# Attention of the 96-row heads: value products taken four key tiles at a time

## Chip, cores and metric

The kernel runs on one core of a Trainium2 chip. The metric is the device time of the whole program in microseconds (us), the median over several executions. One execution was also taken by the hardware profiler, and all rows below are from that one.

## What is computed

One inference step of a two-layer trunk on 2048 latent tokens and 128 context tokens. Each layer has four branches; the change touches only the attention of branch A, four heads whose queries and keys have 96 channels (64 plus a 32-channel rotary part) and whose values have 64. Heads of branch D (64 channels) run through the same code after them.

```python
def block_attention(q, k, v, scale):
    ...
        s = jnp.einsum('bqgrd,bkgd->bgrqk', qblk, k).astype(jnp.float32) * scale
        p = jax.nn.softmax(s, axis=-1).astype(v.dtype)
        return jnp.einsum('bgrqk,bkgd->bqgrd', p, v)
    ...

    q_a = mla_queries(a_q, prm['mla_q_norm_g'][l], prm['mla_w_uq'][l], prm['mla_q_head_g'][l], rope_a)
    k_a, v_a = mla_keys(ckv, a_r, prm['mla_w_ukv'][l], prm['mla_k_head_g'][l], rope_a)
    if latent:
        k_c, v_c = mla_keys(ctx[0], ctx[1], prm['mla_w_ukv'][l], prm['mla_k_head_g'][l], None)
        k_a = jnp.concatenate([k_c, k_a], axis=1)
        v_a = jnp.concatenate([v_c, v_a], axis=1)
    o_a = block_attention(q_a, k_a, v_a, MLA_QK ** -0.5).reshape(b, L, MLA_W) * jax.nn.silu(a_g)
```

## The kernel before

The program runs its phases one after the other, twice (once for each layer): channels, gates, heads, scan, attention, output. `attention_phase` walks over 16 blocks of queries, B = 0 to 15: eight heads, two blocks of 1024 queries each. B = 0 to 7 belong to the four 96-row heads, B = 8 to 15 to the four 64-row heads. Each block has 17 key tiles of 128 keys, numbered u (or v) = 0 to 16.

The softmax is done in two passes. The first pass finds the maximum of each query's scores, one block ahead of its use. TensorE's `fill(B + 1, r)` writes 1024 unrefined scores for each of 128 queries into the one PSUM tile `p1` (two matmuls, L1902; for r = 0 eight short ones, L1890), and VectorE's `reduce(B + 1, r)` takes their maximum (L2105, L2102). There is a single `p1`, so `fill(r)` waits for `reduce(r - 1)` on the semaphore `red_done`, and the wait sits on the fill's weight load. After the 17th reduction `maxima` folds the maxima together, `max_row` (L1931) turns them into a row, and ScalarE writes the row into the query tile (L2034).

The second pass is the attention itself. `scores(B, v)` is six matmuls (L1959 to L1961) into one of two PSUM tiles `ST`; it waits for the exponential of tile v - 2. ScalarE makes the exponentials (L2079) into five SBUF buffers `Pb`; a buffer is written again after both `pv` and `add` of five tiles before. `pv(B, v)` (L1973) is the value product, on 128 rows by 64 columns of the array, accumulated in `OT`; each call is four rows of the profile. VectorE's `add(B, v)` (L2149, for the first pair L2147) sums the probabilities into `acc`. The sum over the partitions comes later, in `denominators(B - 1)` (16 matmul rows with one column each, L1940), then `inverse` on VectorE and `turn` (four transposes, L1948), which turns the output.

Beside this, in blocks B = 2 to 5, the output weights of the next phase are prepared: `high` on ScalarE (L2067) and `low` on VectorE (L2155) at u = 6 and u = 9.

All engines take their instructions in the order in which the code emits them. TensorE's order in a block before: fill(u), scores(u), scores(u + 1), fill(u + 1), then pv(u - 2) and pv(u - 1), for u = 0, 2, 4 and so on; the denominators come after scores(3), the turn after scores(7); at the end pv(14), the maximum row, pv(15). pv(16) is taken in the next block after fill(1). That makes ten stretches of value products in a block (one of one tile, seven of two tiles, two of one tile). VectorE's order is reduce(u), add(u - 1), with `low` behind the add.

Of the kernel before, what the change touches and what calls it, by code (L numbers as in the profile page):

```python
# [29 lines left out]
DC = D // P  # L30
# [45 lines left out]
START = 1  # L76
# [41 lines left out]
def emit(ins, sem, eng, value):  # L118

    ins.then_inc(sem, 1)  # L120
    eng.wait_ge(sem, value + START)
# [1575 lines left out]
def attention_phase(nc, A, K, S, l, F, O, spare):  # L1697
# [7 lines left out]
    NKT = NLAT + 1  # L1705
# [5 lines left out]
    DVE_ADDS = list(range(1, NKT))  # L1711
# [4 lines left out]
    def is_mla(h):  # L1716
        return h < NMLA

    with ExitStack() as x:
# [27 lines left out]
        q = {n: s.sem(n) for n in names}  # L1747
# [4 lines left out]
        def loads(h, part):  # L1752
            return head_loads(l, h, part)
# [113 lines left out]
        def _(pe):  # L1867
# [83 lines left out]
            def scores(B, kt):  # L1951
                h, b = divmod(B, PER)
                par, unit = h % 2, B * NKT + kt
                ks = slice(kt * P, (kt + 1) * P)
                for half in range(2):
                    out = ST[unit % 2][:, half * 512:(half + 1) * 512]
                    qs = slice(b * QB + half * 512, b * QB + half * 512 + 512)
                    if is_mla(h):
                        pe.matmul(out, K1[par][0:RM, ks], Q1[par][0:RM, qs], start=True, stop=False)  # L1959
                        pe.matmul(out, K1[par][0:QK, ks], Q2[par][0:QK, qs], start=False, stop=False)  # L1960
                        mm = pe.matmul(out, K2[par][0:QK, ks], Q1[par][0:QK, qs], start=False, stop=True)  # L1961
                    else:
                        pe.matmul(out, K1[par][:, ks], Q1[par][:, qs], start=True, stop=False)
                        mm = pe.matmul(out, K2[par][:, ks], Q2[par][:, qs], start=False, stop=True)  # L1964
                mm.then_inc(q["st_done"], 1)
# [17 lines left out]
            for B in range(NSB):  # L1983
                h, b = divmod(B, PER)
                last = B == NSB - 1
                pe.wait_ge(q["mrow_ready"], B + 1 + START)
                if b == 0:
                    pe.wait_ge(q[f"v_loaded{h % 2}"], 16 * (h // 2 + 1) + START)
                if b == PER - 1 and not last:
                    for part in range(2):  # L1990
                        pe.wait_ge(K.qk_loaded[(h + 1) % 2][part], loads(h + 1, part))
                    if h + 1 in (NMLA, NMLA + 1):
                        pe.wait_ge(q["ones_set"], h + 2 - NMLA + START)
                for u in range(0, NKT, 2):
                    if not last:
                        fill(B + 1, u)
                    for v in range(u, min(u + 2, NKT)):
                        if B * NKT + v >= 2:

                            pe.wait_ge(q["exp_done"], B * NKT + v - 1 + START)  # L2000
                        scores(B, v)
                    if last and u == 4:
                        context_scores()
                    elif last and u == 12:
                        context_turn()
                    elif last and u == 16:
                        context_values()
                    if u == 2 and B:
                        denominators(B - 1)
                    if u == 6 and B:  # L2010
                        turn(B - 1)
                    if u < NKT - 1 and not last:
                        fill(B + 1, u + 1)
                    if u == 0 and B:

                        pv(B - 1, NKT - 1)
                    elif 0 < u < NKT - 1:
                        pv(B, u - 2)
                        pv(B, u - 1)
                pv(B, NKT - 3)  # L2020
                if not last:
                    max_row(B + 1)
                pv(B, NKT - 2)
# [72 lines left out]
        @block.vector  # L2096
        def _(dve):
            def reduce(B, r):
                dve.wait_ge(q["p1_done"], B * NKT + r + 1 + START)
                made = ST[1] if B == 0 and r % 2 else p1  # L2100
                if r == 0:
                    ins = dve.tensor_reduce(mx[:, :, WIDE], made[:, :].rearrange("p (t k) -> p t k", t=NT_Q), AX.X, ALU.max)  # L2102
                else:
                    t, w = divmod(r - 1, WIDE)
                    ins = dve.tensor_reduce(mx[:, t, w:w + 1], made[:, :], AX.X, ALU.max)  # L2105
                ins.then_inc(q["red_done"], 1)

            def maxima(B):
                dve.wait_ge(q["red_done"], (B + 1) * NKT + START)
                out = mtm[:, :, QK:RM] if is_mla(B // PER) else mtg[:, :, :]  # L2110
                if B == 0:
                    dve.wait_ge(q["zeroed"], 1 + START)
                dve.tensor_reduce(out, mx[:, :, :], AX.X, ALU.max, negate=True).then_inc(q["negm_ready"], 1)

            def inverse(B):

                dve.wait_ge(q["den_done"], B + 1 + START)
                if B:
                    dve.wait_ge(q["o_ready"], 8 * B + START)
                dve.reciprocal(rden[:, :], misc[:, 0:NT_Q]).then_inc(q["rden_ready"], 1)  # L2120

            def context_maxima():

                dve.wait_ge(q["c_s_done"], 1 + START)
                dve.tensor_reduce(cmx[:, :], p1[:, :].rearrange("p (h k) -> p h k", k=P), AX.X, ALU.max,
                                  negate=True).then_inc(q["c_mx_ready"], 1)

            def context_output():

                dve.wait_ge(q["c_e_ready"], NH + START)  # L2130
                emit(dve.reciprocal(csum[:, :], csum[:, :]), q["c_r_ready"], dve, 1)
                dve.wait_ge(q["c_pv_done"], 1 + START)
                dve.tensor_tensor(cO[:, :, :], p1[:, 0:NH * HD].rearrange("p (h d) -> p h d", d=HD),
                                  csum[:, :].unsqueeze(2).broadcast_to([P, NH, HD]), ALU.mult).then_inc(q["c_o_ready"], 1)

            def add(B, u):

                sums, k = acc[B % 2], DVE_ADDS.index(u)
                if k:
                    dve.wait_ge(q["acc_done"], B * NADD + k + START)  # L2140
                unit = B * NKT + u
                prob = Pb[unit % NPB]
                dve.wait_ge(q["exp_done"], unit + 1 + START)
                if u == 1:
                    if B >= 2:
                        dve.wait_ge(q["den_done"], B - 1 + START)
                    ins = dve.tensor_tensor(sums[:, :], Pb[(unit - 1) % NPB][:, :], prob[:, :], ALU.add)  # L2147
                else:
                    ins = dve.tensor_tensor(sums[:, :], sums[:, :], prob[:, :], ALU.add)  # L2149
                ins.then_inc(q["acc_done"], 1)  # L2150

            def low(c):

                dve.wait_ge(q["w_high"], c + 1 + START)
                dve.tensor_tensor(O.lo[:, c, :], O.raw[c % 2][:, :], O.hi[:, c, :].bitcast(F32), ALU.subtract).then_inc(q["w_low"], 1)  # L2155

            def halve_gains():

                dve.wait_ge(q["gains"], 48 + START)
                for t_, by in ((O.lg, 0.5), (O.lb, 0.5), (O.ng, 2.0)):  # L2160
                    dve.tensor_scalar(t_[:, :], t_[:, :], by, None, ALU.mult)

            for r in range(NKT):
                reduce(0, r)
            maxima(0)
            for B in range(NSB):
                h, b = divmod(B, PER)
                for u in range(NKT):
                    if B < NSB - 1:
                        reduce(B + 1, u)  # L2170
                        if u == NKT - 1:
                            maxima(B + 1)
                    if u - 1 in DVE_ADDS:
                        add(B, u - 1)
                    if B == NSB - 1 and u == 6:
                        context_maxima()
                    if u == 4 and B:
                        inverse(B - 1)
                    if 2 <= B < 2 + DC // 2 and u in (6, 9):
                        low(2 * (B - 2) + u // 9)  # L2180
                    if B == NSB - 1 and u == 16:
                        halve_gains()
                add(B, NKT - 1)
            inverse(NSB - 1)
            context_output()
# [355 lines left out]
```

## Time and profile before

| | us |
|---|---|
| median of 3 executions | 4058.41 (4056.80 to 4058.57) |
| profiled execution, its own time | 4057.69 |
| its span in the profile | 4055.7 |
| busy TensorE (matmuls) | 3644.3 (90%) |
| busy VectorE | 2897.1 (71%) |
| busy ScalarE | 1501.5 (37%) |
| mean granted TensorE clock | 0.938 of full |

In the rows, PE is TensorE's matmuls, PEld its weight loads, DVE VectorE, ACT ScalarE, POOL GpSimd. A row of the timeline has its start, its duration, the engine, the line of the code, the operation, the tiles (out<-in), the shape and how many instructions it merges; in brackets the idle time of the engine before it and what ended it. TensorE overlaps its matmuls and their ends are modelled, so starts are to be read, not ends.

### The profile page before, as it was taken

The numbers are of one execution on the slowest core, as the hardware profiler recorded it, in microseconds if no ns is written. First come the engines' busy times: TensorE is split into PE (matmuls) and PEld (weight loads), VectorE is DVE, ScalarE is ACT, GpSimd is POOL, SyncE is SP. The second block draws the span as 40 slices with busy tenths as digits, with TensorE's granted clock in tenths as the row PEclk, the third lists the DMA queues.
The fourth block names the chain that finished last, engine by engine and source line by source line (L and its number), as shares of the span: only waits on it lengthen the run. The fifth ranks groups of instructions, "written<-read, shape, count | busy, mean of one in ns | idle before, by whom it ended". The sixth has DMA issues, their size and how long they took to land. (4 is left out here: it accounts for less than half of the span.)

```text
span 4055.7 us, 51257 instructions
## 1 busy us (share of the span) xinstructions
PE 3644.3 (90%) x18304; PEld 2578.0 (64%) x18304; DVE 2897.1 (71%) x5006; ACT 1501.5 (37%) x3066; POOL 181.4 (4%) x263
## 2 busy tenths in 40 slices
PE   6798969948999999997969989696889999999899
PEld 1697858836565555555759968585556555554577
DVE  1453978858677778876745479687877777888676
ACT  0661104447244344451136411242833443444311
POOL 0000000000100000001100000000010000000010
PEclk8898989969899999998989989898879999999899
DMA  7554536650322222204435354465341202320243
GB/s 286 179 175 130 173 126 176 185 147 29 75 64 64 43 43 43 43 29 150 165 130 193 121 162 164 132 196 148 106 89 46 59 27 43 63 56 13 84 157 131
DMA packets 340870, 450.83 MB, mean 111 GB/s; under 512 B 134152, under 2 KB 272776, under 8 KB 323744
## 3 DMA queue, kind: packets, MB, share of 16 engines
q1 hardware_dynamic: 323424, 324.62, 25.6%
q0 software_dynamic: 17216, 123.22, 11.7%
q8 instruction: 136, 2.23, 0.2%
q14 instruction: 94, 0.77, 0.1%
HBM read 291.64 MB, written 156.10 MB: 110 GB/s over the span
## 5 line engine op out<-in xcount | busy, mean ns | idle before, releaser
L2079 ACT ACTIVATE attn_Pb<-attn_ST 128x1024 f32<-128x1024 f32 x544 | 547.4, 1027 | 874.8 <-PE attn_ST L1961 514.8
L2105 DVE TENSOR_REDUCE attn_mx<-attn_p 128x1 f32<-128x1024 f32 x496 | 607.5, 1225 | 267.5 <-PE attn_p L1902 260.4
L2149 DVE TENSOR_TENSOR attn_acc<-attn_acc,attn_Pb 128x1024 f32<-128x1024 f32 x480 | 584.2, 1217 | 29.9 <-ACT attn_Pb L2079 28.5
L1973 PE MATMUL attn_OT<-attn_Pb,attn_V 128*64 128x512 f32 x2176 | 549.2, 619 | 0.0
L546 PE MATMUL chan_b<-chan_hh,w_in_hi 128*128 128x256 f32 (+1 forms) x1152 | 328.9, 286 | 0.9 <-DVE w_in_lo L405 0.8
L547 PE MATMUL chan_b<-chan_hh,w_in_lo 128*128 128x256 f32 (+1 forms) x1152 | 326.0, 283 | 0.0
L548 PE MATMUL chan_b<-chan_hl,w_in_hi 128*128 128x256 f32 (+1 forms) x1152 | 326.0, 283 | 0.0
L865 DVE SCALAR_TENSOR_TENSOR gate_GY<-gate_win,gate_fw,gate_GY 128x1096 f32<-128x1096 f32 x240 | 311.5, 1366 | 0.4
L1973 PEld LDWEIGHTS attn_OT<-attn_Pb,attn_V 128*64 128x64 f32 x2176 | 130.0, 138 | 226.5 <-issue 193.3
L828 PE MATMUL gate_b<-w_in_hi,gate_ht 128*128 128x512 f32 x544 | 213.6, 393 | 34.9 <-DMA gate_ht<-scratch_HT 34.9
L546 PEld LDWEIGHTS chan_b<-chan_hh,w_in_hi 128*128 128x128 f32 x1152 | 222.4, 193 | 1.3 <-DVE w_in_lo L405 1.3
L547 PEld LDWEIGHTS chan_b<-chan_hh,w_in_lo 128*128 128x128 f32 x1152 | 222.5, 193 | 0.0
L548 PEld LDWEIGHTS chan_b<-chan_hl,w_in_hi 128*128 128x128 f32 x1152 | 222.2, 193 | 0.0
L2316 PE MATMUL out_pY<-ahead_hi,out_oTh 128*128 128x512 f32 x544 | 220.6, 405 | 0.0
L2318 PE MATMUL out_pY<-ahead_hi,out_oTl 128*128 128x512 f32 x544 | 215.5, 396 | 0.0
L1964 PE MATMUL attn_ST<-attn_Q,attn_K 128*128 128x512 f32 x544 | 214.3, 394 | 0.0
L2317 PE MATMUL out_pY<-ahead_lo,out_oTh 128*128 128x512 f32 x544 | 214.1, 394 | 0.0
L829 PE MATMUL gate_b<-w_in_lo,gate_ht 128*128 128x512 f32 x544 | 213.3, 392 | 0.0
L830 PE MATMUL gate_b<-w_in_hi,gate_ht 128*128 128x512 f32 x544 | 213.1, 392 | 0.0
L839 ACT ACTIVATE gate_TH<-gate_b 128x512 f32<-128x512 f32 x68 | 40.7, 599 | 347.4 <-PE gate_b L830 267.1
L1902 PE MATMUL attn_p<-first_K,first_Q 96*128 96x512 f32 (+1 forms) x352 | 149.7, 479 | 9.7 <-DVE attn_mx L2105 9.0
L1902 PE MATMUL attn_p<-attn_K,attn_Q 96*128 96x512 f32 (+1 forms) x512 | 152.5, 462 | 5.0 <-DVE attn_mx L2105 5.0
(366 smaller groups left out, 7239.3 us busy)
## 6 DMA issues: line engine op xcount, KB each, us to landing
gate_ht<-scratch_HT POOLq DMA_DIRECT2D x34, 1024.0 KB, 6.2
head_ht<-scratch_HT POOLq DMA_DIRECT2D x34, 1024.0 KB, 5.4
mod_w<-in_w_mod SPq DMA_DIRECT2D x16, 1536.0 KB, 12.0
scratch_HT<-chan_hh SPq DMA_DIRECT2D x34, 512.0 KB, 2.9
scratch_HT<-chan_hl SPq DMA_DIRECT2D x34, 512.0 KB, 4.0
scratch_G<-gate_GT SPq DMA_DIRECT2D x34, 512.0 KB, 3.4
out_G<-scratch_G SPq DMA_DIRECT2D x30, 512.0 KB, 4.9
scratch_QM<-head_QST SPq DMA_DIRECT2D x34, 384.0 KB, 3.4
```

Of the source, the lines that this page charges most:

```text
L546: pe.matmul(dst, hi[:, c, cols], H, start=(c == 0), stop=False)
L547: pe.matmul(dst, lo[:, c, cols], H, start=False, stop=False)
L548: mm = pe.matmul(dst, hi[:, c, cols], L, start=False, stop=(c == DC - 1))
L865: ins = dve.scalar_tensor_tensor(y, win[i][:, f, k:k + WIN], fw[:, f, k:k + 1], y, ALU.mult, ALU.add)
L1902: mm = pe.matmul(out[:, c * 512:(c + 1) * 512], qt, kt, start=True, stop=True)
L1964: mm = pe.matmul(out, K2[par][:, ks], Q2[par][:, qs], start=False, stop=True)
L1973: mm = pe.matmul(OT[o * HD:(o + 1) * HD, :], V[par][:, kt, :], Pb[unit % NPB][:, o * 512:(o + 1) * 512], start=(kt == 0), stop=(kt == NKT ...
L2079: act.activation(Pb[unit % NPB][:, :], ST[unit % 2][:, :], ACT.Exp).then_inc(q["exp_done"], 1)
L2105: ins = dve.tensor_reduce(mx[:, t, w:w + 1], made[:, :], AX.X, ALU.max)
L2149: ins = dve.tensor_tensor(sums[:, :], sums[:, :], prob[:, :], ALU.add)
L2316: pe.matmul(pY[par][:, cols], oTh[par][:, c, :], wh[:, c, cols], start=(c == 0), stop=False)
L2318: mm = pe.matmul(pY[par][:, cols], oTl[par][:, c, :], wh[:, c, cols], start=False, stop=(c == DC - 1))
```

## The change

In blocks of the 96-row heads (`is_mla(h)`, B = 0 to 7) TensorE gets an order of its own. One fill now stands ahead of each score tile (after it, for tiles 1 and 3). The value products are collected: pv(0 to 3) after scores(5), pv(4 to 7) after scores(9), pv(8 to 11) after scores(13), pv(12 to 14) after scores(16), then the maximum row and pv(15); pv(16) follows in the next block after scores(1), and fill(1) comes right behind it. The denominators follow fill(3), the turn follows scores(7). The stretches of value products are six in a block. VectorE's order is reduce(u) for each u as before, with the additions moved: reduce 6, add 5, (low), reduce 7, reduce 8, add 6, reduce 9, add 7, add 8, (low), and the same with every four tiles from u = 2 to 13; from u = 14 on reduce(u), add(u - 1) as before. The order of the 64-row heads is not changed; `low` is left out there, where it had no block to run in.

```diff
@@ attention_phase, TensorE @@
+                if is_mla(h):
+                    for v in range(NKT):
+                        if v != 3 and v != 1:
+                            fill(B + 1, v)
+                        if B * NKT + v >= 2:
+
+                            pe.wait_ge(q["exp_done"], B * NKT + v - 1 + START)
+                        scores(B, v)
+                        if v == 1:
+                            if B:
+                                pv(B - 1, NKT - 1)
+                            fill(B + 1, 1)
+                        if v == 3:
+                            fill(B + 1, 3)
+                            if B:
+                                denominators(B - 1)
+                        if v == 7 and B:
+                            turn(B - 1)
+                        if v in (5, 9, 13):
+                            for w in range(v - 5, v - 1):
+                                pv(B, w)
+                    for w in range(NKT - 5, NKT - 2):
+                        pv(B, w)
+                    max_row(B + 1)
+                    pv(B, NKT - 2)
+                    continue
@@ attention_phase, VectorE @@
+                if is_mla(h):
+                    for u in range(NKT):
+                        reduce(B + 1, u)
+                        if u == NKT - 1:
+                            maxima(B + 1)
+                        at = u % 4 if 2 <= u < 14 else 2
+                        for w in {2: (u - 1,), 3: (), 0: (u - 2,), 1: (u - 2, u - 1)}[at]:
+                            if w in DVE_ADDS:
+                                add(B, w)
+                        if u == 4 and B:
+                            inverse(B - 1)
+                        if 2 <= B < 2 + DC // 2 and u in (6, 9):
+                            low(2 * (B - 2) + u // 9)
+                    add(B, NKT - 1)
+                    continue
...
-                    if 2 <= B < 2 + DC // 2 and u in (6, 9):
-                        low(2 * (B - 2) + u // 9)
```

## Rows read from the trace of the kernel before

**Rows 1.** The page, 40 slices of the span: busy tenths of an engine
```profile
PE   6798969948999999997969989696889999999899
...
DVE  1453978858677778876745479687877777888676
```

**Rows 2.** Windows, blocks 2, 3 and 7 of the first layer
```profile
core 0: us, PE busy (x) PEld busy (x) DVE busy (x) ACT busy (x) POOL busy (x), PEclk, DMA share, GB/s
...
1147.25:1201.06 53.81, 53.40 (x241) 32.60 (x239) 41.51 (x38) 22.34 (x30) 1.63 (x4) 1.00 0.38 95
1201.06:1256.52 55.46, 55.06 (x241) 32.88 (x239) 41.51 (x38) 22.34 (x30) 0.64 (x2) 0.97 0.08 24
...
1419.56:1474.09 54.53, 54.12 (x241) 29.73 (x240) 39.20 (x36) 20.57 (x28) 0.88 (x1) 0.97 0.02 6
```

**Rows 3.** Timeline of PE, two key tiles of block 1: fill, value products, fill, scores
```profile
1135.97 0.62 PE L1902 MATMUL attn_p<-attn_K,attn_Q 96*128 96x512 f32 x2
1136.52 1.94 PE L1973 MATMUL attn_OT<-attn_Pb,attn_V 128*64 128x512 f32 x8
1138.39 0.74 PE L1902 MATMUL attn_p<-attn_K,attn_Q 96*128 96x512 f32 x2
1138.97 0.40 PE L1959 MATMUL attn_ST<-first_Q,first_K 97*128 97x512 f32 x1
...
1141.76 0.62 PE L1902 MATMUL attn_p<-attn_K,attn_Q 96*128 96x512 f32 x2
```

**Rows 4.** Timeline, end of block 2: a stretch of one value tile, then the maximum row
```profile
1200.05 1.08 PE L1973 MATMUL attn_OT<-attn_Pb,attn_V 128*64 128x512 f32 x4
...
1201.06 1.11 PE L1931 MATMUL attn_p<-ident,attn_mtm 128*97 128x128 f32 x8
```

**Rows 5.** Timeline, VectorE around the fills of rows 3
```profile
1136.63 1.23 DVE L2105 TENSOR_REDUCE attn_mx<-attn_p 128x1 f32<-128x1024 f32 x1 [0.90 <-PE attn_p L1902]
...
1137.77 1.22 DVE L2149 TENSOR_TENSOR attn_acc<-attn_acc,attn_Pb 128x1024 f32<-128x1024 f32 x1
```

**Rows 6.** Timeline of block 2, a fill that waited for its reduction
```profile
1153.82 1.08 PE L1973 MATMUL attn_OT<-attn_Pb,attn_V 128*64 128x512 f32 x4
1153.93 1.23 DVE L2105 TENSOR_REDUCE attn_mx<-attn_p 128x1 f32<-128x1024 f32 x1 [2.08 <-PE attn_p L1902]
...
1155.20 0.30 PEld L1902 LDWEIGHTS attn_p<-attn_K,attn_Q 96*128 96x128 f32 x2 [1.19 <-DVE attn_mx L2105]
1155.21 0.74 PE L1902 MATMUL attn_p<-attn_K,attn_Q 96*128 96x512 f32 x2 [0.31 <-DVE attn_mx L2105]
...
1155.79 0.40 PE L1959 MATMUL attn_ST<-attn_Q,attn_K 97*128 97x512 f32 x1
```

**Rows 7.** Timeline of block 2: the denominators and the turn on PE
```profile
1158.35 0.40 PE L1961 MATMUL attn_ST<-attn_Q,attn_K 96*128 96x512 f32 x1
1158.58 1.84 PE L1940 MATMUL attn_misc<-ones,attn_acc 128*128 128x1 f32 x16
1160.29 0.71 PE L1902 MATMUL attn_p<-attn_K,attn_Q 96*128 96x512 f32 x2
...
1171.95 0.60 PE L1948 MATMUL attn_misc<-ident,attn_OTs 128*128 128x128 f32 x4
1172.31 0.71 PE L1902 MATMUL attn_p<-attn_K,attn_Q 96*128 96x512 f32 x2
```

**Rows 8.** Timeline of block 2, VectorE with `low` between an addition and a reduction
```profile
1179.99 1.21 DVE L2149 TENSOR_TENSOR attn_acc<-attn_acc,attn_Pb 128x1024 f32<-128x1024 f32 x1
1181.12 1.22 DVE L2155 TENSOR_TENSOR ahead_lo<-w_in_raw,ahead_hi 128x1024 fp32r<-128x1024 f32 x1
1182.25 1.22 DVE L2105 TENSOR_REDUCE attn_mx<-attn_p 128x1 f32<-128x1024 f32 x1
```

**Rows 9.** Windows in block 3: the denominators, and what follows them
```profile
1211.20:1214.60 3.40, 3.40 (x24) 2.92 (x22) 0.94 (x1) 2.02 (x2) 0.00 (x0) 1.00 0.00 0
1214.60:1218.00 3.40, 3.40 (x9) 0.77 (x8) 2.36 (x2) 0.00 (x0) 0.00 (x0) 0.50 0.00 0
```

## Prediction

> **What bounds the kernel now.** I began with the slices of the page: TensorE is at 9 tenths in most of them, VectorE at 6 to 8 [rows 1]. So the next question is whether TensorE waits anywhere in the blocks of the 96-row heads, and whether VectorE, which frees `p1`, has room. I cut the first layer's attention into blocks, from maximum row to maximum row. Block 2 takes 53.81 us, with 53.40 us of matmuls and 41.51 us of VectorE; block 7, whose fills are already those of a 64-row head, 54.53 [rows 2]. Block 3 takes 55.46, 1.65 us more than block 2, at a mean clock of 0.97 against 1.00 [rows 2]; blocks 4 and 6 repeat block 2 and blocks 1 and 5 repeat block 3, in both layers. TensorE's order therefore sets the time, and a change to it shows in full, once for each of 8 blocks in 2 layers.
>
> Next I read two key tiles in the timeline [rows 3]. From fill to fill it is 5.79 us (1135.97 to 1141.76). A score matmul takes 0.233 us: from the first score at 1138.97 to the fill at 1141.76 there are twelve. That leaves the fill, the stretch of two value tiles and the second fill with 3.00 us, and here the cost of changing over is to be seen. The reader should see three steps: fill to value products 0.55 us where two matmuls are 0.47; the stretch 1.87 us; fill to scores 0.58 where two matmuls are 0.47. A stretch of one tile takes 1.01 us (1200.05 to 1201.06) [rows 4], so one more tile costs 0.86 us and a stretch of n tiles 0.15 + 0.86 n. The changeover into and out of value products is 0.08 + 0.15 + 0.11 = 0.34 us for each stretch. That is what the change can save.
>
> **The change part by part.**
>
> *Fewer stretches.* Ten in a block become six: 4 x 0.34 = 1.36 us less in each block. A stretch of four tiles appears nowhere in the trace. Its length, 0.15 + 4 x 0.86 = 3.59 us, is drawn out from one and two tiles; as the two-tile stretch has no gap in its middle, I take it as it is. If the gap does not grow and does not vanish, the bounds are 0 and twice 0.34 for a saved stretch, so 0 to 2.7 us.
>
> Of the array's change of shape the Trainium skill, "TensorEngine Tiling (Array Packing)", Key Properties, says that a change of tiling mode drains TensorE. The 0.34 us agrees [rows 3, 4], and by that rule alone the change would be a gain: 16 blocks x 1.36 = 22 us (rival B).
>
> *A fill for each score tile, with no value products between.* Here is the price. A fill must wait until the reduction before it has left `p1`. With the fill's first matmul at time 0, the reduction starts at 0.66 (1135.97 to 1136.63) and takes 1.23 [rows 3, 5]. The next fill's weight load follows its end by 0.05 (1153.93 + 1.23 = 1155.16, load at 1155.20), and from that load to the scores behind the fill it is 0.58, which is 0.47 for the two matmuls and 0.11 for weights that no matmul hides [rows 6]. So two fills can't begin closer than 0.66 + 1.23 + 0.05 + 0.11 = 2.04 us. Before, the nearest two were parted by two score tiles or by value products, 2.42 us or more, and only the pair around pv(16) waited. Now a fill and a score tile are 8 x 0.233 = 1.87 us: each such fill is 0.17 us late, even with VectorE idle.
>
> *VectorE's order.* A reduction or an addition holds VectorE for 1.14 us until the next starts (1136.63 to 1137.77) [rows 5]. Four tiles of the cycle, from fill 6 at 0:
> - reduce 6 starts at 0.66, add 5 at 1.80, VectorE is free at 2.94. Fill 7 starts at 2.04 (0.17 late).
> - fill 7 is ready to be reduced at 2.70, but VectorE isn't until 2.94. Fill 8 can start at 2.94 + 1.23 + 0.05 + 0.11 = 4.33; TensorE wanted it at 2.04 + 1.87 = 3.91 (0.42 late).
> - No addition stands behind reduce 7, so fill 9 is 0.17 late, at 6.37.
> - its scores end at 8.24; then 0.08 + 3.59 + 0.11 for four value tiles. Fill 10 starts at 12.02. Reductions and additions 7 and 8 are hidden under the value products.
>
> The same four tiles take 2 x 5.79 = 11.58 us now. One stretch is saved (0.34) and 0.76 us of waits are added: 0.42 us worse.
>
> *The fill moved behind pv(16).* Fill 1 and fill 2 now stand next to each other. Fill 2 wants to start 0.47 after fill 1 and can at 2.04: 1.57 us of idle. Before, pv(16) lay between. It ended at 1153.82 + 1.01 = 1154.83 and the weight load came at 1155.20: 0.37 [rows 4, 6]. So 1.20 us more. What queues behind fill 2 is all of scores 2 and 3, and with them ScalarE. Fill 4 is covered: behind fill 3 stand the denominators, 1.71 us (1158.58 to 1160.29) [rows 7], and 0.47 + 1.71 = 2.18 is more than 2.04. Fill 8 is covered by the turn, 0.36 us by its starts (1171.95 to 1172.31) [rows 7] and about 0.4 with a part of the fill's weight load behind it, against the 0.42 that it lacks.
>
> *Additions to a plain block* (1 and 6): fill 2 +1.20; fills 5, 7, 9, 11, 13, 15 at 0.17 = 1.02; fills 12 and 16, each behind an addition and with nothing to cover it, 0.84; less 1.36. Sum +1.70 us.
>
> *Blocks 2 to 5* have `low`. At u = 6 it stands behind add 5 and holds VectorE for another 1.14 us (1181.12 to 1182.25) [rows 8]: reduce 7 starts at 4.08 instead of 2.94, fill 8 at 5.47, where TensorE with the turn is ready at 2.04 + 1.87 + 0.4 = 4.3. That is +1.15. The second `low`, at u = 9, is under the value products: no cost; if that cover were gone, again 1.1. Sum +2.85 us each. Before, `low` cost nothing: fills were far enough apart.
>
> *Block 0* has no denominators, no turn and no pv(16). Fill 2 waits as before; fill 4 has nothing to cover it (+1.57), nor has fill 8 (+0.42); with 1.86 for the others and 1.36 saved, +2.5 us.
>
> *Block 7* fills for a 64-row head, a shape whose changeovers now come once per fill. No row shows such a fill between scores of 96 rows. I take a plain block's +1.7, with 0 and 4 as bounds.
>
> *Exponentials.* exp(5), exp(9) and exp(13) need a buffer that the collected value products free about 1 us later. The scores that wait for them come two tiles later: nothing on the path. The waits on POOL's and SP's queues keep their places. No cost.
>
> Sum for a layer: 2.5 + 3 x 1.7 + 4 x 2.85 = 19.0; for two, 38.0 us. On the profiled execution's 4057.7 us (0.7 under the median of the runs) that is 4095.7.
>
> **The granted clock.** In block 3 TensorE has half its clock for 3.4 us right behind the denominators (0.50 against 1.00 in the 3.4 us before) [rows 9]: 16 matmul rows with one column. In block 2 the same work brings no drop. A drop costs 1.65 us [rows 2]; there are four in a layer, in blocks 1, 3, 5 and 7. Now 1.57 us of idle stand a few us ahead of the denominators, and other waits beside the turn. I take one or two more drops in each layer, +5 us: 4100. Bounds: none left, -13; two in every block but the first, 20 more, +33.
>
> The Trainium skill, "TensorE: Matmul & The Clock Gate", in its section on a second failure mode, tells of short idle times between groups of matmuls that make the clock swing. By that rule alone the drops would grow; no row of before decides by how much.
>
> **The rivals.**
>
> *A: as worked out,* 4100.
>
> *B: faster.* The waits at `p1` all but vanish: the reduction of one fill is finished within the fill and scores behind it. Then only the saved stretches are left, 16 x 1.36 = 22 us, and the time is 4036. It decides from the point at which the waits added to a block fall below 1.36 us; I have 3.06. For it: VectorE is busy 41.5 of 53.8 us [rows 2], so it has the throughput. Against it: the 0.66, 1.23 and 0.05 us are a chain through one buffer, which no spare throughput shortens, and fill 2 stands right behind fill 1.
>
> *C: nothing that can be measured.* A late fill behind scores costs nothing, because its weights load while the scores drain (all the late fills in the rows stand behind value products). Then the 0.17s and 0.42s go, and fill 2 and `low` stay: per layer 0.2 in block 0, -0.16 in three blocks, +1.0 in four, 3.7 us; for two 7.5, the time 4065.
>
> *D: the long stretches are no shorter.* The gap belongs to each pair of tiles, wherever it stands: the 22 us are not saved, 4122.
>
> *E: much more of the clock.* Two drops in every block but the first, 4129, and a dearer block 7 on top, up to 2.3 us in each layer, 4133.
>
> **How the numbers follow.** A 0.77, B 0.04, C 0.06, D 0.07, E 0.06. The likeliest is A, 4100. The range is 4078 to 4130: at its foot A without any drop (4083) and some 5 us less of waits, at its top D and nearly all of E; it leaves out B, C and the last of E, 0.12 or so. A measurement of this kernel can tell 0.2% (8 us) from no change; C lies at the edge of that. Faster 0.05, same 0.05, slower 0.90.
>
> **What the profile would show.** Right: plain blocks near 55.5 us and blocks 2 to 5 near 56.6, both at full clock; PE's idle time before L1902 put down to L2105, at 1.5 us once a block; stretches of 16 value rows 3.6 us apart from the next fill; block 8 unchanged at 44.7. Wrong: fills 1.87 us apart behind each other, or reductions that start later than 0.66 us after their fill with VectorE idle. If the waits stand as said and the time does not, the clock column of the windows has the rest.

## The result, and the profile after

| | before | changed |
|---|---|---|
| median | 4058.49 us (4056.80 to 4062.11) | 4118.14 us (4116.19 to 4119.61) |
| span of the profiled execution | 4055.7 us | 4117.9 us |
| the eight 96-row blocks, first / second layer | 439.1 / 439.2 us | 470.9 / 468.2 us |
| half-clock time in these blocks, both layers | 52.3 us | 107.8 us |
| all else in the span | 3177.3 us | 3178.8 us |

The ratio is 1.0145, interval 1.0128 to 1.0163: slower by 59.7 us where 42 were forecast. All of it lies in the 96-row blocks, 60.8 us in the profiles.

Windows of the changed kernel follow, cut from maximum row to maximum row: block 3, block 7 and block 8 of the first layer. Columns as in [rows 2].

```profile
core 0: us, PE busy (x) PEld busy (x) DVE busy (x) ACT busy (x) POOL busy (x), PEclk, DMA share, GB/s
1213.79:1271.80 58.01, 55.51 (x240) 33.81 (x238) 41.33 (x38) 22.57 (x29) 2.01 (x4) 0.97 0.09 27
1444.85:1507.26 62.41, 60.99 (x241) 33.88 (x240) 39.03 (x36) 20.69 (x27) 2.54 (x2) 0.86 0.02 5
1507.26:1551.98 44.72, 44.31 (x206) 22.56 (x204) 37.18 (x35) 19.70 (x27) 4.32 (x7) 1.00 0.45 91
```

Block 3 takes 58.01 us, block 2 the same (58.04); before they took 55.46 and 53.81 [rows 2]. VectorE's work did not grow (41.33 us). The first 64-row block is as before, 44.7. Two things are to be seen in block 3: TensorE idles for 2.5 us, where it idled for 0.4, and the mean clock is 0.97; it is below 1.00 in all eight blocks now. Block 7 stands out with a mean clock of 0.86.

The same in the list of waits of the changed kernel (engine, line, releaser: total us, times, longest). Most waits of a weight load are covered by a running matmul; the second row, time in which TensorE did nothing, is the one to read:

```profile
PEld attn_p L1902 <- DVE attn_mx L2131: 196.7, 269, 1.8
...
PE attn_p L1902 <- DVE attn_mx L2131: 37.3, 54, 1.3
```

The timeline at pv(16), changed kernel, block 3. It answers [rows 6]:

```profile
1220.91 0.73 PE L1902 MATMUL attn_p<-first_K,first_Q 96*128 96x512 f32 x2
...
1221.68 1.23 DVE L2131 TENSOR_REDUCE attn_mx<-attn_p 128x1 f32<-128x1024 f32 x1 [3.30 <-PE attn_p L1902]
1222.95 0.30 PEld L1902 LDWEIGHTS attn_p<-first_K,first_Q 96*128 96x128 f32 x2 [1.75 <-DVE attn_mx L2131]
1222.96 0.74 PE L1902 MATMUL attn_p<-first_K,first_Q 96*128 96x512 f32 x2 [1.32 <-DVE attn_mx L2131]
...
1223.53 0.39 PE L1959 MATMUL attn_ST<-attn_Q,attn_K 97*128 97x512 f32 x1
```

Fill 1 starts at 1220.91, its reduction 0.77 later, and the weights of fill 2 at 1222.95, 2.04 us after fill 1. TensorE did nothing for 1.32 us in between. Nothing else stands between.

Further on, tiles 6 to 9 of the same block, PE and then DVE:

```profile
1237.54 0.73 PE L1902 MATMUL attn_p<-first_K,first_Q 96*128 96x512 f32 x2
...
1239.58 0.73 PE L1902 MATMUL attn_p<-first_K,first_Q 96*128 96x512 f32 x2
...
1242.98 0.73 PE L1902 MATMUL attn_p<-first_K,first_Q 96*128 96x512 f32 x2 [0.81 <-DVE attn_mx L2131]
...
1245.03 0.73 PE L1902 MATMUL attn_p<-first_K,first_Q 96*128 96x512 f32 x2
...
1247.08 3.65 PE L1973 MATMUL attn_OT<-attn_Pb,attn_V 128*64 128x512 f32 x16
1250.67 0.74 PE L1902 MATMUL attn_p<-first_K,first_Q 96*128 96x512 f32 x2
```

```profile
1238.30 1.23 DVE L2131 TENSOR_REDUCE attn_mx<-attn_p 128x1 f32<-128x1024 f32 x1 [2.59 <-PE attn_p L1902]
1239.44 1.22 DVE L2175 TENSOR_TENSOR attn_acc<-attn_acc,attn_Pb 128x1024 f32<-128x1024 f32 x1
1240.58 1.22 DVE L2181 TENSOR_TENSOR ahead_lo<-w_in_raw,ahead_hi 128x1024 fp32r<-128x1024 f32 x1
1241.71 1.22 DVE L2131 TENSOR_REDUCE attn_mx<-attn_p 128x1 f32<-128x1024 f32 x1
1243.76 1.22 DVE L2131 TENSOR_REDUCE attn_mx<-attn_p 128x1 f32<-128x1024 f32 x1 [0.82 <-PE attn_p L1902]
```

The fills start 2.04 apart, then 3.40 (reduce 7 starts at 1241.71 only, when `low` has left VectorE), then 2.05. The 16 rows of four value tiles take 1250.67 - 1247.08 = 3.59 us. The row of line L2181 is `low`.

Last, the clock: windows of the changed kernel in block 3 (the denominators, then what follows them) and in block 7 (idle time at fill 2, then 17 us):

```profile
1226.80:1229.70 2.90, 2.90 (x22) 2.72 (x21) 1.69 (x2) 0.75 (x1) 0.00 (x0) 1.00 0.00 0
1229.70:1233.10 3.40, 3.40 (x9) 2.64 (x8) 3.01 (x4) 1.86 (x2) 0.00 (x0) 0.51 0.00 0
1451.70:1455.00 3.30, 1.98 (x11) 1.24 (x10) 2.18 (x2) 0.69 (x2) 0.00 (x0) 1.00 0.00 0
1455.00:1472.10 17.10, 17.10 (x49) 10.97 (x49) 8.68 (x9) 3.27 (x4) 0.00 (x0) 0.50 0.00 1
```

### The profile page after: what moved, and what is told of

Read it like the earlier page. It is cut to its first block and busy times, and to the rows that moved or that the text cites. A ratio compares the mean times of both kernels' runs of the same rounds, so it can differ in the third digit from the quotient of the medians.

```text
span 4117.9 us, 51257 instructions
## 1 busy us (share of the span) xinstructions
PE 3681.2 (89%) x18304; PEld 2603.6 (63%) x18304; DVE 2894.9 (70%) x5006; ACT 1505.0 (37%) x3066; POOL 181.0 (4%) x263
## 5 line engine op out<-in xcount | busy, mean ns | idle before, releaser
L1973 PE MATMUL attn_OT<-attn_Pb,attn_V 128*64 128x512 f32 x2176 | 527.8, 609 | 0.0
```

The source lines that it names most:

```text
L1973: mm = pe.matmul(OT[o * HD:(o + 1) * HD, :], V[par][:, kt, :], Pb[unit % NPB][:, o * 512:(o + 1) * 512], start=(kt == 0), stop=(kt == NKT ...
```

## The experiments

Ratios are to the kernel before. Lengths of blocks below are at full clock where the window says 1.00. "Half-clock time" is the sum of half-clock stretches in blocks 1 to 7 of both layers in the profile: 27 us before, 75 us in the changed kernel. It is read from one execution, and that execution can lie some 10 us beside the median of its kernel; the medians and ratios do not depend on it. The part of the span outside the 96-row blocks, too, goes from 3170.5 to 3184.8 us over the profiles of the study. So the terms at full clock are read from single blocks, and what a kernel is worth from the medians. The theory under test: two fills can't begin closer than 2.04 us (one `p1`), or 2.28 with an addition between the reductions, and the rest is the clock.

**fill(1) ahead of pv(16) again.**

```diff
                         if v == 1:
+                            fill(B + 1, 1)
                             if B:
                                 pv(B - 1, NKT - 1)
-                            fill(B + 1, 1)
```

> The changed kernel with one edit: in the blocks of the 96-row heads fill(1) stands before pv(16) again. Theory 1 (one buffer p1, two fills can't begin closer than 2.04 us): fill 2 waits 0.37 instead of 1.57 us, 1.2 us less in 14 blocks, 17 us less. If the idle time at fill 2 is also what makes the clock fall, the half-clock stretches of blocks 1 to 7 become fewer and up to 20 us more go: between 4081 and 4101 us against the changed kernel's 4118. Rival (the denominators make the clock fall, wherever the idle time is): the half-clock time stays at about 107 us in the 96-row blocks of both layers and the time is 4101.

Measured: 4088.07 us, ratio 1.0068 (1.0051 to 1.0085). Blocks 3 and 4 of the first layer:

```profile
1211.98:1267.38 55.40, 53.91 (x241) 32.64 (x239) 41.19 (x38) 22.58 (x29) 2.01 (x4) 1.00 0.10 29
1267.38:1324.18 56.80, 55.27 (x241) 33.84 (x239) 41.32 (x38) 22.57 (x29) 0.00 (x0) 0.97 0.36 86
```

55.40 us at full clock: block 2's 53.81 of before, plus the 2.85 forecast, less 1.20, is 55.46. The two windows also price a half-clock stretch in this order of work: 56.80 - 55.40 = 1.40 us. So the move of one fill accounts for 30 of the 60 us. In the profiles the 96-row blocks of both layers are 34.5 us shorter (904.6 against 939.1): 16.8 are the wait of 1.20 in 14 blocks, and the half-clock time of all 16 blocks falls from 107.8 to 66.3 us, 12 stretches, 17 us. The expected 4081 to 4101 holds, nearer its foot; the rival's unchanged 107 us does not.

**`low` at u = 9 and 13 in place of 6 and 9.**

```diff
-                        if 2 <= B < 2 + DC // 2 and u in (6, 9):
-                            low(2 * (B - 2) + u // 9)
+                        if 2 <= B < 2 + DC // 2 and u in (9, 13):
+                            low(2 * (B - 2) + u // 13)
```

> The changed kernel with the two splits of output weights (low) of blocks 2 to 5 moved from u = 6 and 9 to u = 9 and 13, behind the additions that lie under the value products. Theory 1: fill 8 of these blocks waits no longer for a reduction held up by low, 1.15 us less in 8 blocks: plain blocks and blocks 2 to 5 are then alike, 9 us less, 4109. Rival (VectorE has room enough, low is on no path): 4118.

Measured: 4115.16 us, 1.0140 (1.0123 to 1.0157). Block 2:

```profile
1154.66:1211.58 56.92, 55.25 (x241) 33.74 (x239) 41.34 (x38) 22.57 (x29) 0.00 (x0) 0.97 0.34 88
```

With one half-clock stretch in either, 56.92 stands against 58.04: 1.12 us, as theory 1 has it. But the whole gained some 3 us, not 9, and the intervals of the two kernels overlap (the executions of this one run from 4108.54 to 4121.89), so the medians alone do not decide between theory 1 and the rival; the block does. In the profile the half-clock time is 85 us where it was 75. That the clock took the missing 6 us fits, but rests on one execution of each.

**Half-length reductions, in both kernels.** Maximum over the first 512 of each 1024 scores, exponentials of a quarter of the scores (a second edit, `scale=0.25` in the exponential, not shown). Both leave out part of the computation.

```diff
-                    ins = dve.tensor_reduce(mx[:, t, w:w + 1], made[:, :], AX.X, ALU.max)
+                    span = 512 if 1 <= B <= NMLA * PER else QB
+                    ins = dve.tensor_reduce(mx[:, t, w:w + 1], made[:, 0:span], AX.X, ALU.max)
```

> The changed kernel, but in the blocks of the 96-row heads each reduction of 1024 scores reads only the first 512 (the maximum is then taken over half of the keys), and the exponentials are of a quarter of the scores so that they stay finite; both leave out part of the computation. A reduction should take some 0.65 instead of 1.23 us. Theory 1: fills may then be 1.45 us apart, less than the 1.87 of a fill and a score tile, so all waits go but about 1 us at fill 2; four changeovers saved in each of 16 blocks (22 us) against 14 us at fill 2: some 8 us below the kernel before with the same reductions, if the clock is alike. Rival (long stretches are no shorter): 14 us above it.

> The kernel before with the same two edits (maximum over the first 512 of each 1024 scores in the blocks of the 96-row heads, exponentials of a quarter of the scores). Theory 1: it waits for a reduction only at fill 2, 0.37 us in 14 blocks; that goes: 4053. Rival (the kernel before is held by VectorE too): well below 4050.

Measured: 4057.97 (0.9991, 0.9981 to 1.0000) and 4050.43 (0.9979, 0.9969 to 0.9988). A block at full clock, first of the changed kernel so cut (block 1), then of the one before (block 3):

```profile
1092.67:1145.75 53.08, 52.20 (x240) 33.19 (x239) 31.04 (x35) 20.67 (x27) 2.03 (x4) 1.00 0.10 28
```

```profile
1204.79:1258.22 53.43, 53.33 (x241) 32.59 (x239) 32.96 (x37) 22.35 (x30) 0.64 (x2) 1.00 0.08 25
```

53.43 against 53.81 is the 0.37 us that fill 2 waited before. A shortened reduction takes 0.69 us, and in block 1 of the changed kernel fills 1 and 2 start 1.51 us apart (1099.79 to 1101.30), 1.04 more than the 0.47 of a fill. Four changeovers less (1.36) and this wait make 53.43 - 1.36 + 1.04 = 53.11; it is 53.08. So the saving is there once the reductions are short, and the loss of such a block at full clock hangs on their length. The expected 8 us below the kernel before with the same reductions did not come (7.5 us above): half-clock time 55 against 31 us. That miss is the clock again.

**Additions collected under the value products.** VectorE adds tiles 1 to 4 behind reduce 5, and so on.

```diff
-                        at = u % 4 if 2 <= u < 14 else 2
-                        for w in {2: (u - 1,), 3: (), 0: (u - 2,), 1: (u - 2, u - 1)}[at]:
+                        for w in {5: (1, 2, 3, 4), 9: (5, 6, 7, 8), 13: (9, 10, 11, 12), 16: (13, 14, 15)}.get(u, ()):
```

> The changed kernel with VectorE's additions collected: 1 to 4 behind reduce 5, 5 to 8 behind reduce 9, 9 to 12 behind reduce 13, 13 to 15 behind reduce 16. Theory 1: no reduction stands behind an addition but the first after each stretch of value products; fill 8 (blocks without the turn), 12 and 16 are late by 0.17 instead of 0.42, 0.5 us less in a block, but four additions (4.6 to 5 us) outlast the 3.6 us of value products and hold the next reduction, about 1 us late, so fill 7 and its like wait longer: about even, 4110 to 4130. Rival (VectorE's order does not matter, only the chain through p1): 4118 less nothing.

Measured: 4139.85 us, 1.0205 (1.0187 to 1.0223), beyond the 4130. Block 2:

```profile
1152.10:1209.55 57.45, 53.95 (x241) 32.56 (x239) 42.23 (x38) 22.54 (x29) 0.00 (x0) 1.00 0.33 86
```

57.45 at full clock against 56.6 worked out for the changed order: collecting four is worse by 0.8. The stretch of value products starts at 1183.34 and the next fill at 1186.92; on VectorE, and at the fill after that, it reads

```profile
1183.20 4.99 DVE L2175 TENSOR_TENSOR attn_acc<-attn_acc,attn_Pb 128x1024 f32<-128x1024 f32 x4
1188.11 1.22 DVE L2181 TENSOR_TENSOR ahead_lo<-w_in_raw,ahead_hi 128x1024 fp32r<-128x1024 f32 x1
1189.24 1.22 DVE L2131 TENSOR_REDUCE attn_mx<-attn_p 128x1 f32<-128x1024 f32 x1
...
1190.51 0.73 PE L1902 MATMUL attn_p<-attn_K,attn_Q 96*128 96x512 f32 x2 [1.46 <-DVE attn_mx L2131]
```

The four additions outlast the value products, and the second `low`, no longer hidden under them, comes on top: the fills are 3.59 us apart (1186.92 to 1190.51). The expectation had left this `low` out. With 102 us of half clock on top it is the slowest kernel of the study. The changed kernel's own order of additions is not the worst choice.

**Denominators in the gap behind fill(1).**

```diff
-                        if v != 3 and v != 1:
+                        if v != 1:
                             fill(B + 1, v)
...
                             fill(B + 1, 1)
-                        if v == 3:
-                            fill(B + 1, 3)
                             if B:
                                 denominators(B - 1)
```

> The changed kernel with the denominators moved into the gap between fill(1) and fill(2), and fill(3) before scores(3). Theory 1: their 1.71 us fill the 1.57 us of idle time; fills 3 and 4 are then late by 0.17 and 0.42 instead. In a block -1.57 + 0.6 = -1.0 us, 14 us less in all, 4104; if idle time at fill 2 makes the clock fall more than the denominators do, fewer half-clock stretches and down to 4085. Rival (the denominators themselves make the clock fall): half-clock time as in the changed kernel, 4104 or more.

Measured: 4084.75 us, 1.0063 (1.0040 to 1.0087). Block 2:

```profile
1149.74:1205.39 55.65, 54.34 (x240) 32.50 (x238) 41.09 (x38) 22.57 (x29) 0.00 (x0) 1.00 0.34 89
```

56.6 - 1.0 = 55.6, measured 55.65. The half-clock time falls to 48 us. Both say the same as the first run: filling the idle time is worth more than its length. By how much is loose here: this kernel's four executions lie between 4077.91 and 4096.99 us.

**Fills spread inside the score tiles.** If 2.28 us between fills is what is wanted, it can be had: 8 score matmuls between two fills make 2.33. `scores_part(B, v, lo, hi)` emits matmuls lo to hi - 1 of the six.

```diff
+                    for g in range(2, NKT, 4):
+                        n = min(4, NKT - g)
+                        fill(B + 1, g)
+                        scores_part(B, g, 0, 6)
+                        scores_part(B, g + 1, 0, 2)
+                        fill(B + 1, g + 1)
+                        scores_part(B, g + 1, 2, 6)
+                        scores_part(B, g + 2, 0, 4)
...
+                        fill(B + 1, g + 2)
+                        scores_part(B, g + 2, 4, 6)
+                        if n == 4:
+                            scores_part(B, g + 3, 0, 6)
+                            fill(B + 1, g + 3)
+                            for w in range(g - 2, g + 2):
+                                pv(B, w)
```

> Value products collected as in the changed kernel, but fills spread inside the score tiles: after pv(16) (fill(1) before it, as in the kernel before) the order of four tiles is fill, 8 score matmuls, fill, 8, fill, 8, fill, four value tiles, so fills begin 0.47 + 8 x 0.233 = 2.33 us apart; VectorE takes reduce(u), add(u - 1) as before, low at u = 5 and 9. Theory 1 (fills not closer than 2.04, with an addition between not closer than 2.28): no wait but the 0.37 us at fill 2, and the four saved changeovers show in full, 1.36 us in 16 blocks: 22 us below the kernel before, 4036, if the clock is as there; blocks at 52.4 us at full clock. Rival (long stretches of value products are no shorter, or the buffers of the exponentials hold up the scores): 4058 or more.

Measured: 4048.67 us, 0.9972 (0.9962 to 0.9983). PE around four value tiles in block 3, then windows of blocks 3 and 4 and of blocks 1 to 7 together:

```profile
1222.27 0.72 PE L1902 MATMUL attn_p<-first_K,first_Q 96*128 96x512 f32 x2
1222.82 2.02 PE L1963 MATMUL attn_ST<-attn_Q,attn_K 96*128 96x512 f32 x8
1224.68 0.62 PE L1902 MATMUL attn_p<-first_K,first_Q 96*128 96x512 f32 x2
1225.23 3.65 PE L1989 MATMUL attn_OT<-attn_Pb,attn_V 128*64 128x512 f32 x16
```

```profile
1196.20:1248.54 52.34, 51.94 (x241) 33.27 (x239) 41.20 (x38) 22.57 (x29) 2.00 (x4) 1.00 0.10 31
1248.54:1302.41 53.87, 53.47 (x240) 34.21 (x239) 41.32 (x38) 22.56 (x29) 0.00 (x0) 0.97 0.36 91
1088.41:1464.89 376.48, 373.65 (x1668) 233.64 (x1666) 282.68 (x254) 152.26 (x197) 13.42 (x18) 0.97 0.19 47
```

No fill waits but fill 2, for 0.31 us as in the kernel before: 1222.27 to 1224.68 is 2.41 us, and 1.86 of it are eight score matmuls. A block at full clock takes 52.34 us, 1.47 under 53.81; forecast 1.4. The long stretches do give what they promised once nothing waits. The whole gained 11 us where 22 were expected: 44 us of half-clock time where there were 27, though a block idles no more than before (0.40 us). So idle time can't be the only cause. The profiled execution took 4038.47 us, the fastest of eight and 10 us under the median; the others can have had more of it.

**One-matmul denominators.** In blocks 1 to 7 one matmul takes the place of the eight (2 rows instead of 16); seven eighths of the denominators are left out. In the kernel before, in the changed one (there with fill(3) ahead of scores(3)), and in the one with spread fills.

```diff
-                for t in range(NT_Q):
-                    mm = pe.matmul(misc[:, t:t + 1], acc[B % 2][:, t * P:(t + 1) * P], K.ones[:, 0:1], start=True, stop=True)
+                if B < NMLA * PER - 1:
+                    mm = pe.matmul(misc[:, 0:NT_Q], acc[B % 2][:, 0:P], K.ones[:, 0:NT_Q], start=True, stop=True)
+                else:
+                    for t in range(NT_Q):
+                        ...
```

> The kernel before, but in blocks 1 to 7 the denominators are one matmul on the first 128 queries' sums instead of eight (two profile rows instead of 16); seven eighths of the denominators are left out. Theory D (the 1.7 us of one-column matmuls make the clock fall): no half-clock stretch in blocks 1 to 7, where there are four in each layer now; in each layer 7 x 1.5 us of matmuls and 4 x 1.65 us of clock go, 17 us, 4024 for both. Theory R (any sum of small gaps does it, the denominators have no special part): stretches remain; 21 us of matmuls go and the time is about 4037.

> The changed kernel with the same one-matmul denominators in blocks 1 to 7 and fill(3) before scores(3), so that no idle time arises where they stood: only the 1.57 us at fill 2 and the late fills remain. Theory D (only the denominators make the clock fall): no half-clock stretch in blocks 1 to 7, which then take 56.6 - 1.5 + 0.6 = 55.7 us in blocks 2 to 5. Theory I (idle time at fill 2 makes it fall too): stretches of half clock remain in about every block, and these blocks take some 57.

> The kernel with spread fills, with the same one-matmul denominators in blocks 1 to 7. It has neither idle time nor denominators. Theory D: no half-clock stretch in blocks 1 to 7, where there are 6 to 9 in a layer now; 14 x 1.5 us of matmuls and 15 or so x 1.55 us of clock go: about 44 us less than with spread fills. Theory R: half-clock stretches remain, 21 us less.

Measured: 4025.96 (0.9912, 0.9897 to 0.9927), 4070.98 (1.0031, 1.0022 to 1.0041) and 4005.05 (0.9863, 0.9848 to 0.9878). Blocks 1 to 7 of the kernel before so cut, blocks 2 and 4 of the changed one, blocks 1 to 7 of the one with spread fills:

```profile
1093.81:1458.69 364.88, 362.04 (x1571) 214.07 (x1570) 283.77 (x254) 150.94 (x198) 11.80 (x17) 1.00 0.20 48
```

```profile
1148.57:1204.04 55.47, 52.95 (x226) 31.00 (x224) 41.11 (x38) 22.55 (x29) 0.00 (x0) 1.00 0.36 90
1259.51:1319.12 59.61, 57.07 (x227) 34.38 (x225) 41.32 (x38) 22.54 (x29) 0.00 (x0) 0.91 0.34 82
```

```profile
1093.41:1449.66 356.25, 353.41 (x1571) 218.09 (x1569) 282.16 (x254) 152.40 (x197) 13.45 (x18) 1.00 0.21 50
```

In the first and third the clock is 1.00 for all of blocks 1 to 7, in both layers: without the 1.7 us of one-column matmuls there is not one half-clock stretch, and the times are those of theory D to 2 us (4026 for 4024, 4005 for 4005). In the changed kernel, which still idles at fill 2 in each block (1.57 us late, of which the rows show 1.32 as idle), 12 of 14 blocks are at full clock; block 4 of the first layer has one stretch of 10 us, block 5 of the second one of 3.4. So theory I, which expected a stretch in about every block, fails; but theory D, which expected none, does not hold in full either. Both stretches begin behind the idle time at fill 2 and ahead of what is left of the denominators. Block 4 of the first layer, from fill 2 on (the two rows of the denominators come at 1274.31):

```profile
1268.67 0.73 PE L1902 MATMUL attn_p<-first_K,first_Q 96*128 96x512 f32 x2 [1.32 <-DVE attn_mx L2133]
...
1270.50:1280.70 10.20, 10.20 (x26) 7.86 (x25) 6.46 (x8) 4.01 (x4) 0.00 (x0) 0.50 0.16 36
```

**Denominators in four pieces**, with spread fills; nothing is left out.

```diff
-                        scores_part(B, g, 0, 6)
+                        for i in range(3):
+                            scores_part(B, g, 2 * i, 2 * i + 2)
+                            if g == 2 and B:
+                                denominators(B - 1, 2 * i, 2 * i + 2)
                         scores_part(B, g + 1, 0, 2)
                         fill(B + 1, g + 1)
                         scores_part(B, g + 1, 2, 6)
+                        if g == 2 and B:
+                            denominators(B - 1, 6, 8)
```

> The kernel with spread fills, all computed, with the denominators in four pieces of two matmuls between pairs of score matmuls of tiles 2 and 3. The work is the same. Theory D: thinned out among full matmuls they make the clock fall less often; up to 15 stretches of 1.55 us go, down to 4013 to 4025 us. Rival (the clock does not mind how the one-column matmuls are spread): as with spread fills, 0.997 of the kernel before, or a little more for the further steps between kinds of matmul.

Measured: 4025.11 us, 0.9914 (0.9900 to 0.9928), faster than both kernels of the case. PE where the pieces stand, and blocks 1 to 7:

```profile
1206.87 0.63 PE L1964 MATMUL attn_ST<-attn_Q,attn_K 97*128 97x512 f32 x2
1207.34 0.50 PE L1940 MATMUL attn_misc<-ones,attn_acc 128*128 128x1 f32 x4
```

```profile
1093.61:1460.83 367.22, 364.37 (x1669) 228.91 (x1668) 282.34 (x254) 152.27 (x197) 13.43 (x18) 1.00 0.20 48
```

The clock is 1.00 throughout, and the seven blocks take 367.22 us where they took 376.48 with the denominators in one piece (and 382.29 before). The same 16 rows, thinned out among full matmuls, bring no fall of the clock in 14 blocks. The profiled execution took 4032.70 us, the slowest of five; its time outside the 96-row blocks is 3184.8 us. The kernel before with its denominators in pieces was not run.

## Why the prediction was right, and where it was off

**The changeover, 0.34 us each.** Right. The stretch of four tiles took 3.59 us, the very figure drawn out from one and two tiles; the kernel with spread fills shows the saving in full. Rival D is out.

**Two fills 2.04 us apart.** Right to 0.02 us, behind value products, behind a fill and behind scores. One sign that I had named as wrong did come: the reductions start 0.76 or 0.77 us after their fill with VectorE idle (1237.54 to 1238.30), not 0.66. The chain is no longer for it; I had put a piece of it in the wrong place: a fill whose weights load late takes 0.57 us to its scores, so the 0.11 for the weights lies behind the fill's recorded start and not ahead of it (1239.58 for the load and for the fill; 0.77 + 1.23 + 0.04 is again 2.04). Rival C, that a late fill behind scores costs nothing, is out: 1237.54 to 1239.58 is such a pair. The fill begins 0.29 us after the last score matmul where a step is 0.23, and its scores 0.57 after it where 0.47 would do: the 0.17 us, to 0.01. Rival B is out with it; the half-length reductions show that the point from which it would decide is a matter of the reduction's length.

**fill(1) behind pv(16), +1.20.** Right as a wait: with the fill back, block 3 takes 55.40 us in place of 56.6.

**`low`, +1.15 in blocks 2 to 5.** Right: 1.12.

**The order of additions.** Right: in block 3 fill 11 starts at 1252.73 and fill 12, whose `p1` is held by a reduction behind an addition, at 1254.99: 2.26 us where 2.28 were worked out.

**The sum.** No block from 2 to 5 of the changed kernel ran wholly at full clock, so its 56.6 us is not read but inferred: 58.01 less the 1.40 of a stretch. Block by block, less such stretches, the changed kernel is longer by 2.8 us in blocks 2 to 5, by 1.75 in blocks 1 and 6 (block 6: 56.97 - 1.40 - 53.80), by 2.1 in block 7 and by 2.2 to 2.5 in block 0 (60.74 - 56.86, less one stretch). That is 19 us in a layer and 38 in both, as forecast. The other 22 to 23 of the 60.8 us are the clock's: the half-clock time in the 96-row blocks grew by 107.8 - 52.3 = 55.5 us, 16 stretches of 3.4 us. That the two agree to the last digit would be luck, since a stretch costs 1.4 to 1.65 us depending on what it falls on.

**The clock.** This is the term that was mis-sized. I took one or two more falls in each layer, 5 us; there were the equivalent of eight more in each, 23 us. The bound of 33 us covered it, so the range held, and the term of rival E, 33 us, was nearer than the five of A. Had the clock behaved as I took it, the time would have been 4100 and not 4118.

The suspect that I named, the idle time at fill 2 ahead of the denominators, was the right one for what the change added. Half-clock time in blocks 1 to 7 of both layers, us, one execution of each kernel, by what stands in the blocks:

| idle time at fill 2 | denominators in one piece | denominators cut to 2 rows |
|---|---|---|
| 1.32 us | 75 (changed) | 14 (changed, so cut) |
| 0.78 us | 55 (changed, half-length reductions) | not run |
| 0.31 us | 27 (before), 27 (changed, fill(1) ahead of pv(16)), 44 (spread fills) | 0 (before), 0 (spread fills) |
| none | 31 (before, half-length reductions) | not run |

Neither alone gives the 75. The kernel before, moreover, had the row to be read, in block 0, which has no denominators and no pv(16):

```profile
1046.60 0.73 PE L1902 MATMUL attn_p<-first_K,first_Q 96*128 96x512 f32 x2 [1.32 <-DVE attn_mx L2105]
...
1047.40:1050.80 3.40, 3.40 (x9) 2.67 (x8) 2.45 (x2) 1.00 (x1) 1.29 (x2) 0.50 0.00 0
```

The same idle time that the change puts into every block is here followed by 3.4 us at half clock. I counted four falls in a layer and left this one out; it would have spoken for more falls than one or two. In the changed kernel block 0 idles so twice, at fill 2 and fill 4, and has two such falls. In the two kernels with half-length reductions this idle time is 0.78 us, and block 0 has no such fall. What the runs do not isolate is one thing that differs from the later blocks: in block 0 the clock had been back at full for 3.4 us only.

**Block 7.** Taken at +1.7 with bounds 0 and 4. With fill(1) back it took 53.74 us at full clock in the first layer; before it was 54.53 less a stretch, 52.9. With the 1.2 us of fill 2 that is 2.1: inside, a little above. In the changed kernel 17 us of half clock made it 62.4.

**Left open.** Why the fall in block 7 of the changed kernel lasted 17 us and not 3.4. It began behind the idle time at fill 2; the second layer's block 7 had 6.8 us. No run isolates it. Open, too, is why the kernel before has a fall in every second block while the blocks between do the same work, and why the idle time at fill 2 is followed by a fall in block 0 every time but in only 2 of 14 later blocks once the denominators are cut down. It is not that any added wait brings falls: the changed kernel with fill(1) ahead of pv(16) keeps the late fills and has 27 us, as the kernel before.

## What to carry to other kernels

When work is regrouped to save changeovers, write down the start of each step that shares a single buffer, and compare the new distance with the chain through the buffer (here matmul, reduction, handover: 2.04 us). If 1.87 us are to be had and 2.04 are needed, the average load of the engines says nothing; the order can be kept if the steps are spread at a finer grain (2.33 us, and the saving appears). Short matmuls with one column are worth spreading too. With spread fills, dealing them out gained 24 us (4048.67 to 4025.11), as much as the 14 x 1.7 us that they take themselves.

## What the runs showed of the hardware that I had not expected

The same 16 rows of one-column matmuls, 1.7 us in one piece, were followed by half clock in every second block of the kernel before, and in most blocks of the one with spread fills; cut to 2 rows, or dealt out four at a time among score matmuls (with spread fills), by none in 14 blocks. They are not needed for a fall: 1.32 us of idle time behind a fill did it in block 0 of both layers, before and after the change. A wait can cost twice its length: fill(1) ahead of pv(16) again took away 17 us of waits, and the 96-row blocks became 34.5 us shorter.

The Trainium skill, "TensorE: Matmul & The Clock Gate", A second HAM failure mode, tells of short idle times between groups of matmuls that make the clock swing. Block 0 agrees, and so do the runs that took the idle time at fill 2 away (27 and 48 us of half clock in place of 75); in block 3 of the kernel before, the clock fell with TensorE busy for all of the 3.40 us before [rows 9].
